# Attention weights transposed by a DMA instead of by TensorE and VectorE, in a streaming encoder layer on eight cores

### Which function is being tuned?

```python
def _grouped_attention(qb, kb, vb, rel, valid, rel_table, sink):
    s = jnp.einsum('bnqkgd,bnjkd->bnkgqj', qb, kb) * (HEAD_DIM ** -0.5)
    s = s + bias                                  # relative bias, 64 queries x 192 keys
    s = jnp.where(valid, s, NEG)
    m = jnp.maximum(jnp.max(s, axis=-1, keepdims=True), sk)
    p = jnp.exp(s - m)
    p = p / (jnp.sum(p, axis=-1, keepdims=True) + jnp.exp(sk - m))
    o = jnp.einsum('bnkgqj,bnjkd->bnqkgd', p.astype(vb.dtype), vb)
...
def _conv_module(glu_in, prev, dw_w, dw_b, ln_g, ln_b, w_conv_out):
    a, g = jnp.split(glu_in, 2, axis=-1)
    z = a * jax.nn.sigmoid(g)                     # then a causal depthwise convolution of width 31
```

### What was edited?

The eight transposes and the copy out of PSUM go. In their place SyncE's queue issues one transposing DMA per step, from `pnb` straight to `PTs`. The values run four steps behind the scores instead of three, `PTs` has three buffers instead of two, and the layout of a buffer is blocks in the order of the source. The DMAs of the transposes stand in the same queue as the convolution's copies: in each turn of the loop first the 16 copies of a block that came ready, then one transpose.

```diff
+LAG = 4
...
-        self.PTs = [cut(47152 + 2048 * i, [2, 4, 128], BF16) for i in range(2)]
-        self.smst = cut(51248, [3, 12], F32)
+        self.PTs = [cut(b, [8, 128], BF16) for b in (47168, 49216, 108640)]
+        self.smst = cut(51264, [3, 12], F32)
...
-        halves = 2 * (len(self.attention_steps()) + 3)
+        halves = 2 * (len(self.attention_steps()) + LAG)
...
-        def transposes(n):
-            pe.wait_ge(self.sig("pool_attn"), ("pn", s, n))
-            ps = self.claim(2, ("pt", s, n), self.sig("dve_attn")).bitcast(BF16)
-            pn = self.pnb[n % 3]
-            for half in range(2):
-                for k in range(4):
-                    c0 = 128 * (4 * half + k)
-                    m = nc.tensor.transpose(out=ps[:, c0:c0 + 128], in_=pn[:, k, 128 * half:128 * half + 128], identity=self.identb[:, :])
-            m.then_inc(done.sem, done.count(("pt", s, n)))
-
         def values(n):
             t, j, b = steps[n]
-            pe.wait_ge(self.sig("dve_attn"), ("pt", s, n))
+            pe.wait_ge(self.sig(f"pt_landed{n % 3}"), (s, n))
             if b == 0:
                 self.claim(3, ("o", s, t, j), self.sig("act_attn"))
-            pts = self.PTs[n % 2]
+            pts = self.PTs[n % 3].rearrange("p (k half) q -> p half k q", half=2)
...
-        for n in range(ns + 3):
+        for n in range(ns + LAG):
             if n < ns:
                 scores(n)
             for piece in pieces[2 * n]:
                 self.pe_piece(s, *piece)
-            if n >= 3:
-                values(n - 3)
-            if 2 <= n < ns + 2:
-                transposes(n - 2)
+            if n >= LAG:
+                values(n - LAG)
...
-        def evacuate(n):
-            dve.wait_ge(self.sig("pe_attn"), ("pt", s, n))
-            self.dve_copy(self.PTs[n % 2].rearrange("p f k q -> p (f k q)"), self.bank(("pt", s, n)).bitcast(BF16), done, ("pt", s, n))
...
                 if n >= 3:
-                    pool.wait_ge(self.sig("pe_attn"), ("pt", s, n - 3))
+                    pool.wait_ge(self.sig(f"pt_landed{n % 3}"), (s, n - 3))
...
-    def sp_conv(self, s):
+    def sp_attention_and_conv(self, s):
 
         sp = self.sp
         sp.wait_ge(self.sig("pool_attn"), ("zeros", s))
...
+        pieces = self.pieces_between(s)
+        ns = len(self.attention_steps())
+        at = {piece: h // 2 for h, half in enumerate(pieces) for piece in half}
+        ready = [max(at["a", c, 2], at["y", c - 2, 2] if c >= 2 else 0) for c in range(8)]
+        for n in range(ns + LAG + 1):
+            for c in range(8):
+                if ready[c] == n - 1:
+                    self.sp_shifts(s, c)
+            if 1 <= n <= ns:
+                self.sp_transpose(s, n - 1)
+        self.sp_cache_rows(s)
+
+    def sp_transpose(self, s, n):
+
+        sp = self.sp
+        d = self.sig(f"pt_landed{n % 3}")
+        sp.wait_ge(self.sig("pool_attn"), ("pn", s, n))
+        if n >= 3:
+            sp.wait_ge(self.sig("pe_attn"), ("o", s, n - 3))
+        i = self.nc.sync.dma_start_transpose(out=self.PTs[n % 3], in_=self.pnb[n % 3].rearrange("p k j -> p (k j)"))
+        i.then_inc(d.sem, d.count((s, n), 16))
+
+    def sp_shifts(self, s, c):
+
+        sp = self.sp
+        sp.wait_ge(self.sig("pool_cc"), (s, c))
+        sp.wait_ge(self.sig("dve_glu"), ("a", s, c, 2))
...
+        for k in range(4):
+            for g in range(4):
+                self.fetch(self.zs[c % 2][32 * k:32 * k + 32, g, 96:ZW - k], self.zc[c % 3][32 * g:32 * g + 32, 96 + k:ZW], f"zs_landed{c % 2}",
+                           (s, c) if k == 3 and g == 3 else (s, c, k, g))
```

More of the change, by code:

```diff
@@ L241, in allocate @@
         self.uT = cut(92264, [8, NQ], BF16)
-        self.tokst = [cut(104552 + 1024 * i, [256], F32) for i in range(4)]
+        self.tokst = [cut(104544 + 1024 * i, [256], F32) for i in range(4)]
         self.ccb = cut(110696, [2, D], BF16)
@@ L905, in act_attention_and_conv @@
         self.act_turn = 0
-        for n in range(ns + 3):
+        for n in range(ns + LAG):
             if n < ns:
                 exponent(n)
-            if n >= 3:
-                output(n - 3)
+            if n >= LAG:
+                output(n - LAG)
             for half in range(2):
@@ L1268, in inverse @@
             r.then_inc(done.sem, done.count(("inv", s, n)))
-        def evacuate(n):
-            dve.wait_ge(self.sig("pe_attn"), ("pt", s, n))
-            self.dve_copy(self.PTs[n % 2].rearrange("p f k q -> p (f k q)"), self.bank(("pt", s, n)).bitcast(BF16), done, ("pt", s, n))
         self.dve_turn = 0
-        for n in range(ns + 3):
+        for n in range(ns + LAG):
             if n < ns:
                 minimum(n)
-            if 2 <= n < ns + 2:
-                evacuate(n - 2)
-            if n < ns:
                 inverse(n)
@@ L1580, in pool_attention_and_conv @@
         used = []
-        for n in range(len(steps) + 3):
+        for n in range(len(steps) + LAG):
             halves = pieces[2 * n:2 * n + 2]
@@ L1675, in sync_program @@
             self.sp_tokens(s)
-            self.sp_conv(s)
+            self.sp_attention_and_conv(s)
             self.sp_residual(s)
@@ new lines, in sp_transpose @@
+    def sp_transpose(self, s, n):
[10 more added lines that the diff above has]
+        sp.wait_ge(self.sig("dve_glu"), ("a", s, c, 2))
+        if s == 0:
+            sp.wait_ge(self.sig("dve_glu"), ("halo", s, c))
+        if c >= 2:
+            sp.wait_ge(self.sig("pe_conv"), ("y", s, c - 2, 2))
+        for k in range(4):
+            for g in range(4):
+                self.fetch(self.zs[c % 2][32 * k:32 * k + 32, g, 96:ZW - k], self.zc[c % 3][32 * g:32 * g + 32, 96 + k:ZW], f"zs_landed{c % 2}",
+                           (s, c) if k == 3 and g == 3 else (s, c, k, g))
@@ L1768, in sp_conv, with sp_cache_rows @@
+    def sp_cache_rows(self, s):
+        sp = self.sp
         sp.wait_ge(self.sig("act_glu"), ("z", s, 7, 0))
```

### What does the profiler show before the change?

The page is one execution under the profiler, slowest core; times in us unless marked ns, Lnnn a source line. Parts: engine busy times, 40 slices in busy tenths (PEclk is TensorE's granted clock), DMA queues, the critical chain, the costliest instruction groups (busy, mean ns, idle before and its releaser), DMA issues.

```text
span 1373.7 us, 28181 instructions; the slowest of 8 cores (1362.9 to 1373.7 us)
## 1 busy us (share of the span) xinstructions
PE 1299.5 (95%) x10000; PEld 739.2 (54%) x10000; DVE 591.3 (43%) x1610; ACT 532.9 (39%) x1430; POOL 322.0 (23%) x435
## 2 busy tenths in 40 slices
PE   1799999999999999999999999999999989999997
PEld 1465555555664565565445655555655456666443
DVE  0355666476226422223473466655822632222125
ACT  1545667454115511113262376654621541111012
POOL 1103444210335200001221244432023510000121
PEclk9999999999999999999999999999999999999999
DMA  9916554578651433764527354547333153344223
GB/s 169 226 37 135 108 101 90 100 200 155 115 102 32 80 74 62 154 143 107 134 108 153 76 119 94 107 98 220 63 62 63 32 111 74 62 75 95 51 55 126
DMA packets 36262, 143.11 MB, mean 104 GB/s; under 512 B 7385, under 2 KB 9433, under 8 KB 26389
## 3 DMA queue, kind: packets, MB, share of 16 engines
q0 software_dynamic: 12432, 83.65, 34.3%
q1 hardware_dynamic: 23693, 57.67, 14.7%
HBM read 193.56 MB, written 11.40 MB: 149 GB/s over the span
## 4 chain that ended last, share of the span: by engine, by line
PE 85%; DMA 5%; ACT 3%; DVE 3%; issue 2%; POOL 1%; SPq 1%; POOLq 0%; DVEq 0%; ACTq 0%
PE psum_all L747 24%; PE psum_all L692 17%; PE psum_all L765 11%; PE psum_all L610 10%; PE psum_all L477 5%; DMA wsl<-wg 5%; PE psum_all L629 5%; PE psum_all L559 3%; PE psum_all L716 2%; PE psum_all L545 2%; PE psum_all L576 2%; DVE hT L1153 1%; ACT arena L805 1%; POOL arena L1650 1%; PE psum_all L484 1%
## 5 line engine op out<-in xcount | busy, mean ns | idle before, releaser
L747 PE MATMUL psum_all<-hT,wsl 128*128 128x384 bf16 x2112 | 345.3, 326 | 7.3 <-DMA wsl<-wg 3.2
L747 PEld LDWEIGHTS psum_all<-hT,wsl 128*128 128x128 bf16 x2112 | 205.8, 98 | 145.2 <-issue 10.3
L1478 DVE TENSOR_TENSOR arena<-psum_all,arena 128x384 bf16<-128x384 f32 x132 | 73.4, 557 | 261.9 <-PE psum_all L747 250.8
L765 PE MATMUL psum_all<-wsl,arena 128*128 128x512 bf16 x792 | 172.9, 379 | 0.0
L1035 ACT ACTIVATE arena<-psum_all 128x384 bf16<-128x384 f32 x132 | 64.8, 492 | 263.8 <-PE psum_all L747 260.7
L1598 POOL TENSOR_TENSOR arena<-arena 128x384 bf16<-128x384 f32 (+2 forms) x152 | 125.4, 846 | 150.4 <-DVE arena L1267 150.4
L894 ACT ACTIVATE arena<-arena 128x193 f32<-128x193 f32 x288 | 127.7, 445 | 80.6 <-DVE arena L1260 80.4
L298 POOL DMA_DIRECT2D wsl<-wg x68 | 37.5, 551 | 500.6 <-PE psum_all L747 241.8
L610 PE MATMUL psum_all<-hT,wsl 128*128 128x416 bf16 (+2 forms) x768 | 146.1, 336 | 0.0
L692 PE MATMUL psum_all<-hT,wsl 128*128 128x384 bf16 x768 | 141.3, 327 | 3.9 <-DMA wsl<-wg 1.7
L692 PE MATMUL psum_all<-arena,wsl 128*128 128x384 bf16 x768 | 141.4, 327 | 0.0
(11 more groups left out here) (119 smaller groups left out, 1364.1 us busy)
## 6 DMA issues: line engine op xcount, KB each, us to landing
wsl<-wg POOLq DMA_DIRECT2D x68, 1024.0 KB, 10.3
arena<-xp SPq DMA_DIRECT2D x34, 512.0 KB, 11.0
wsl<-wd POOLq DMA_DIRECT2D x8, 1408.0 KB, 9.9
yp<-arena SPq DMA_DIRECT2D x16, 512.0 KB, 2.7
arena<-arena SPq DMA_DIRECT2D x64, 78.2 KB, 2.4
arena<-arena SPq DMA_DIRECT2D x64, 78.2 KB, 2.2
arena<-arena SPq DMA_DIRECT2D x64, 78.1 KB, 2.8
arena<-arena SPq DMA_DIRECT2D x64, 78.1 KB, 2.2
```

The lines of the kernel that those rows point to most:

```text
L747: m = nc.tensor.matmul(ps[:, 0:384], lhsT=v[:, kc, c0:c0 + 128], rhs=self.hT[:, kc, n0:n1], start=(kc == 0), stop=(kc == 7))
L765: m = nc.tensor.matmul(bank[t][:, :], lhsT=self.actT[:, 11 * kh + kc, 128 * t:128 * t + 128], rhs=v[:, kc, :], start=(kh == 0 and kc == 0) ...
L1478: i = nc.vector.tensor_tensor(out=self.actT[:, 2 * gi + fc, n0:n1], in0=self.bank(key)[:, 0:384], in1=self.sgs[turn % 2], op=ALU.mult)
```

### How long did it take before?

| | |
|---|---|
| time, median of 3 | 1377.02 us (1376.55 to 1378.97) |
| profiled execution: its own time, its span | 1375.19 us, 1373.7 us |
| spans of the eight cores | 1362.9 to 1373.7 us |
| TensorE busy | 1299.5 us (95%) |
| VectorE, ScalarE, GpSimd busy | 591.3 us, 532.9 us, 322.0 us |
| chain that ended last | PE 85%, DMA 5%, ACT 3%, DVE 3% |
| of it the eight transposes (L559) | 3% on the page, 2.9% in the list of the chain |
| convolution copies `arena<-arena` on SyncE's queue | 256 of about 78 KB, 2.2 to 2.8 us from issue to landing |
| attention stages | about 107 to 274 us and 774 to 935 us from the span's start |

### Faster or slower?

The kernel now needs 3.8% more time.

The changed kernel takes 1428.9 us (1425.82 to 1432.01, 4 runs) where the kernel before took 1376.78 us on the same chip: a ratio of 1.0376, 95% interval 1.0348 to 1.0403, or 52 us more. The profiled run has a span of 1430.4 us on its slowest core, 56.7 us more than before.

A forecast was written before the change was run, and what follows sets the result against it. TensorE's saving alone gave about 1335 us, but SyncE's queue was expected to bound attention: 102 + 72 = 174 us plus some 8 us, about 15 us longer per stage, twice: 1377 + 30 = 1407 us. Predicted 1405 us, range 1335 to 1470 us.

The forecast's parts named there:

- The bound on TensorE: Attention stages: TensorE sets the pace, busy 49.89 and 50.00 of 50 us; losing eight transposes a step saves 40 to 45 us.
- VectorE's copy worth nothing: Attention stages: taking 0.69 us a step off VectorE, busy about 34 of 50 us, gains nothing by itself.
- The load on the queue: SyncE's queue in attention: copies 102 us plus transposes 72 us exceed a 144 us stage; each stage lasts about 15 us longer.
- 2 us of the queue to each transpose: SyncE's queue: estimated hold per transposing DMA, between bounds of 0.65 us and 5.2 us; 72 us a stage.
- 0.8 us to each copy: SyncE's queue: sixteen convolution copies hold it for 12.72 us, so eight blocks of a half take 102 us.
- 8 us of lead-in and tail: Each attention stage: some 8 us added to the 174 us of queue time.
- The order of the queue: SyncE's queue: a transpose behind sixteen copies waits up to 12.7 us, landing just where the value product wants it; unpriced.
- The rival in the prediction: SyncE's queue: transpose under 1.2 us, four-step lag covers copies, TensorE keeps most of 45 us; about 1340 us; faster: 0.37.

### Why the prediction held in direction, and where its sum was off

**The main cause.** The transposes come late for the value products, and TensorE stands still for them: 68.6 us of waits in the two attention stages, where the whole kernel lost 52 us. They are late for two reasons, which runs took apart. On SyncE's queue each block's sixteen copies are issued ahead of the next transpose: with the weight loads of these stages cut from 4096 columns to 64, replacing the sixteen by four DMAs of the same bytes brought the kernel from 1403.9 to 1363.3 us, 40.7 us. And the transposes starve beside GpSimd's 1 MB weight loads on the same DMA engines (issued just after a load, a transpose landed only when the load had): cutting those loads alone brought the changed kernel from 1428.9 to 1403.9 us, 25 us, while the same cut was worth under 2 us to the kernel before. TensorE's waits for transposes fell with the time, from 68.6 us to 44.7 us with the loads cut and to 10.3 us with four DMAs a block besides. The two together are 66 us, more than the loss of 52 us, because under them lies a small gain: with both changes, the kernel is 1.0% faster than before, of which the missing loads by themselves give 0.1%.

**The bound on TensorE, right, its size a little high.** The prediction said TensorE sets the pace and the transposes are worth 40 to 45 us on it. Measured at full clock it is 34.3 us, 0.48 us a step; the row of 0.62 us for eight transposes overlaps its neighbours. In the changed kernel only 10.9 us of busy time went, because the idle time cost a second time. The granted clock fell to 0.94 and 0.90 over the stages, and busy time lies 343.5 - 319.9 = 23.6 us above that of the run with the loads cut and four DMAs a block, which kept its clock at 1.00. So the balance of the two stages is 34.5 us of work less, 23.6 us of slower clock and 70.6 us of idle time: 59.7 us more. No term of the prediction held the clock.

**VectorE's copy worth nothing, right as far as the rows show.** VectorE is busy 44 us less in the two stages and waits for ScalarE instead; no run took its copy away alone.

**The load on the queue, the step that was mis-sized.** The prediction gave 2 us of the queue to each transpose and 0.8 us to each copy, found 174 us needed in a stage that had 144 us, and made that the loss. A transpose holds the queue for 1.255 us, a copy for 0.59 us with 0.04 us between two. The 0.8 us came from one row, 12.72 us for sixteen copies, which lay beside a weight load (begun at 838.10 us). With the measured prices the sum is 128 x 0.63 + 36 x 1.3 = 127 us, less than 144 us. Even as the issues ran, some of them held up, they took about 152 us of the first stage and 143 us of the second; with the prediction's 8 us of lead-in and tail that is less than the stages lasted before. By its own sum the kernel would have come out faster. That the forecast of a slower kernel came true was, as far as this term goes, luck. The loss came from waits; the prediction named one of them, a transpose behind the copies, and gave it no price. What the sum lacked is that the queue does not issue all the time. The transpose at its head waits for a free buffer or for GpSimd's weights, with the copies waiting behind, and a transpose beside a weight load can hold it for long (12.84 us in place of 1.25 us in one run). From the first of the 36 transposes and 128 copies to the last, the first stage took 178 us.

**The order of the queue, right as far as it went.** The prediction said that a transpose behind sixteen copies lands just where the value product wants it. The chain shows that: copies, landing, value product and the next transpose in a loop of 22.65 us. But with the copies issued four at a time and nothing else changed the kernel still took 1425.0 us, in part because TensorE then waited 22.1 us for the copies. The order became worth 21 us only once the weight loads were cut. The rival in the prediction (a transpose cheaper than 1.2 us, TensorE keeping its gain) had the price nearly right (1.255 us) and failed on the company: the copies in the queue and the weight loads beside it.

**What stays open.** With the weight loads cut and four DMAs per block, 20.9 us of the 34.3 us are still lost to idle time of TensorE: 10.3 us are waits for transposes and 7.8 us waits for VectorE's pass over the scores. Why VectorE comes late there is open; its loop with ScalarE is likely, but no run shows it.

### What carries over to other kernels?

Work moved to a DMA takes on that queue's order and the company of every other transfer on the DMA engines; before moving it, look for what is issued ahead of it and what large load runs beside it, and not only at what it costs alone. A price read from one row should be read where nothing runs beside it and where something does, since here the same copy cost 0.63 or 0.8 us. And when one engine is relieved, the next chain may lie close: here it held most of the saving even with the DMAs out of the way.

### What did the runs show of the hardware that was not expected?

A transposing DMA of 128x1024 bf16 (256 KB) lands in 3.4 us in the median, in about 1,056 packets, 1,024 of them of 256 bytes. Thirteen times, in the changed kernel and in the two runs that changed only its copies, one was issued within 1 us after the start of a 1 MB weight load: it landed in 9.0 to 11.1 us, each time 1.0 to 1.2 us after the load itself had landed. Issued 0.2 to 0.3 us ahead of a load, three times, it took 11.1, 17.8 and 19.0 us, and in the two longest cases the load took 17.7 and 20.8 us, where the median of the changed kernel is 10.2 us.

The trace shows how. In the changed kernel a transpose was issued at 278.09 us, beside a load of 277.91 us; the DMA queues from 281.5 to 285.5 us (packets, MB, share of 16 engines; q0 carries GpSimd's loads, q1 SyncE's DMAs):

```profile
q0 software_dynamic: 85, 0.70, 94.9%
q1 hardware_dynamic: 79, 0.02, 3.7%
```

Nearly one small packet went for each packet of 8 KB, which takes 0.949 x 4.0 x 16 / 85 = 0.71 us. When the last packet of the load had started, at 285.6 us, some 930 of the transpose's 1,024 were still to come, and all of them went by 287.8 us. The Trainium skill, page "DMA: Bandwidth & Descriptors", section "Queues, rings and completion order", says that each engine takes turns between queues packet by packet; these counts agree with it.

In the run with the copies issued four at a time the granted clock was 1.00 while TensorE ran without a break, and after a standstill of 11.96 us the 10 us from 160 to 170 us had 0.73; 32 products that take 1.91 us took 3.01 us then, and 3.60 us after another stall, nearly twice, as at 1.2 in place of 2.4 GHz. The Trainium skill, page "TensorE: Matmul & The Clock Gate", section "What's actually happening", says that the throttled state is the default and activity releases it; the trace agrees, with 23.6 us of slower work in the two stages.
